# TensorE stages rolled into hardware loops, and 128 copies of a bias table in place of 32

**Profile.** The page is one execution under the profiler, slowest core; times in us unless marked ns, Lnnn a source line. Parts: engine busy times, 40 slices in busy tenths (PEclk is TensorE's granted clock), DMA queues, the critical chain, the costliest instruction groups (busy, mean ns, idle before and its releaser), DMA issues.

```text
span 2834.0 us, 58376 instructions
## 1 busy us (share of the span) xinstructions
PE 2789.3 (98%) x22948; PEld 2754.8 (97%) x22948; DVE 1662.4 (59%) x2140; ACT 1250.8 (44%) x1531; POOL 138.1 (5%) x181
## 2 busy tenths in 40 slices
PE   7999999999999999999999999999999999999998
PEld 7898999999999999999999999999999999999998
DVE  6666776666666545544555665555655555555444
ACT  5355554344434344433444554444444433344443
POOL 0102210000000000000113200000000000000000
PEclk9999999999999999999999999999999999999999
DMA  6534445555555555555554445555555555555555
GB/s 219 141 127 117 126 148 177 184 192 175 194 183 182 187 185 179 179 196 178 172 184 161 160 164 180 179 179 186 185 187 189 184 184 185 185 178 192 184 175 179
DMA packets 141578, 498.61 MB, mean 176 GB/s; under 512 B 17709, under 2 KB 20141, under 8 KB 141456
## 3 DMA queue, kind: packets, MB, share of 16 engines
q1 hardware_dynamic: 136832, 491.34, 51.1%
q0 software_dynamic: 4624, 5.45, 1.4%
HBM read 494.04 MB, written 2.62 MB: 175 GB/s over the span
## 4 chain that ended last, share of the span: by engine, by line
PE 92%; DVE 3%; ACT 2%; issue 1%; DMA 1%; DVEq 1%; ACTq 0%; SPq 0%
PE acc L1210 30%; PE acc L1212 29%; PE acc L1211 29%; DVE wlo L745 1%; ACT whi L425 1%; PE aux L1252 1%; PE aux L1243 1%; PE aux L1315 0%; PE aux L1313 0%; DMA h<-in_hT 0%; DMA raw<-in_wts 0%; PE aux L1307 0%; PE aux L1426 0%; PE aux L1321 0%; PE aux L1327 0%
## 5 line engine op out<-in xcount | busy, mean ns | idle before, releaser
L745 DVE TENSOR_TENSOR wlo<-raw,whi 128x1024 fp32r<-128x1024 f32 x926 | 1121.5, 1230 | 825.6 <-ACT whi L425 821.1
L1210 PE MATMUL acc<-xh,whi 128*128 128x256 f32 (+2 forms) x4976 | 1419.3, 285 | 22.8 <-DVE wlo L745 16.6
L1212 PE MATMUL acc<-xh,wlo 128*128 128x256 f32 (+2 forms) x4976 | 1405.3, 282 | 0.0
L1211 PE MATMUL acc<-xl,whi 128*128 128x256 f32 (+2 forms) x4976 | 1402.6, 282 | 0.0
L425 ACT ACTIVATE whi<-raw 128x1024 fp32r<-128x1024 f32 x926 | 953.6, 1053 | 840.2 <-PE acc L1212 786.5
L1210 PEld LDWEIGHTS acc<-xh,whi 128*128 128x128 f32 x4976 | 941.5, 189 | 30.3 <-issue 16.6
L1212 PEld LDWEIGHTS acc<-xh,wlo 128*128 128x128 f32 x4976 | 939.2, 189 | 0.0
L1211 PEld LDWEIGHTS acc<-xl,whi 128*128 128x128 f32 x4976 | 938.2, 189 | 0.6
L1210 PE MATMUL acc<-acth,whi 128*128 128x256 f32 x1408 | 396.7, 282 | 0.2 <-DVE wlo L745 0.2
L1212 PE MATMUL acc<-acth,wlo 128*128 128x256 f32 x1408 | 396.1, 281 | 0.0
L1211 PE MATMUL acc<-actl,whi 128*128 128x256 f32 x1408 | 396.0, 281 | 0.0
(11 more groups left out here) (277 smaller groups left out, 2356.7 us busy)
## 6 DMA issues: line engine op xcount, KB each, us to landing
raw<-in_wts SPq DMA_DIRECT2D x928, 512.0 KB, 4.2
h<-in_hT SPq DMA_DIRECT2D x4, 544.0 KB, 4.9
bias<-distances POOLq DMA_DIRECT2D x64, 32.0 KB, 3.4
out_T<-h SPq DMA_DIRECT2D x4, 512.0 KB, 3.5
bias<-in_rp POOLq DMA_DIRECT2D x16, 64.0 KB, 5.4
distances<-quads POOLq DMA_DIRECT2D x1, 512.0 KB, 12.4
bias<-in_rp POOLq DMA_DIRECT2D x8, 44.0 KB, 4.7
bias<-in_rp POOLq DMA_DIRECT2D x8, 42.0 KB, 4.6
```

Source lines behind the costliest of these rows:

```text
L745: dve.tensor_tensor(wlo[:, slot_of(at, j), :], raw[:, slot_of(at, j), :], whi[:, slot_of(at, j), :].bitcast(F32), ALU.subtract).then_inc(l ...
L1210: pe.matmul(dst, hi, x_hi(kt), start=kt == 0, stop=False)
L1211: pe.matmul(dst, hi, x_lo(kt), start=False, stop=False)
L1212: last = pe.matmul(dst, lo, x_hi(kt), start=False, stop=kt == chunks * per_chunk - 1)
```

**Timings so far.**

- time, median of 3: 2834.75 us (2834.43 to 2835.7)
- profiled execution: 2835.7 us, its span 2834.0 us
- granted TensorE clock: 0.999 of full speed
- PE busy: 2789.3 us (98%)
- VectorE busy: 1662.4 us (59%)
- ScalarE busy: 1250.8 us (44%)
- GpSimd busy: 138.1 us (5%)
- weight stream: 928 loads of 512.0 KB, median 4.2 us to landing
- code fetched by DMA: queue q8: 1.64 MB, q14: 0.18 MB
- bias loads of the second block: 64 of 32.0 KB, 3.4 us to landing

**Task.**

```python
# first block
return (jax.nn.silu(gc) * u) @ w_down                  # 5632 -> 2048
# second block: attention with a bias by distance
s_own = jnp.einsum('bhqd,bhkd->bhqk', qc, k_own) * scale
s_own = jnp.where(d_own >= 0, s_own + rel_table[:, rel_bucket(d_own)], NEG)
...
m = (g[:, :, 0] * (ya @ w_br_a) + g[:, :, 1] * (yb @ w_br_b) + g[:, :, 2] * (yc @ w_br_c))
h = h + m @ w_out
h = h + (jax.nn.silu(h_ @ w_gate) * (h_ @ w_up)) @ w_down   # h_ = rms_norm(h, norm_ffn)
```

**Change tried.** Three stages of TensorE's program that were written out (`down`, called twice, the merge and the output projection) become hardware loops, with 2, 4 and 4 turns. `down` does two groups in a turn. The same matmuls are issued in the same order, and the waits that stood at the first group alone are now made in every turn. On GpSimd the distance table is stored in 128 copies in place of 32, and a head's bias is loaded by two DMAs of 128 partitions in place of eight of 32. ScalarE, VectorE and SyncE keep their programs, save the semaphore value at which VectorE takes the bias as landed.

```diff
@@ -38,7 +38,6 @@
 MLA_QK = 192
 WINDOWS = (2, 4, 8, 16)
 DISTS = 2 * SEQ - 1
-COPIES = 32
 BUCKETS = 32
 
 
@@ -105,7 +104,7 @@
 def build(nc, hT, wts, vecs, ident, ones, tril, triu, cos_sin, rp, meta_b, na_mask, relT, onehot,
           neg, inv_count, out):
     NCH = wts.shape[0]
-    dist_dram = nc.dram_tensor("distances", (COPIES, HEADS, DISTS + 1), F32, kind="Internal").ap()
+    dist_dram = nc.dram_tensor("distances", (P, HEADS, DISTS + 1), F32, kind="Internal").ap()
     with ExitStack() as ctx:
         def sb(name, shape, dt=F32):
             return ctx.enter_context(nc.sbuf_tensor(name, shape, dt))
@@ -292,7 +291,6 @@
         assert AT_END.n + RING == NCH
         NCONST = 3 * 16
         NA_DMAS = 7
-        MOBA_LOADS = 2 * (P // COPIES) * 16
 
         def flat(ap):
             return ap.rearrange("p e n -> p (e n)")
@@ -344,7 +342,7 @@
             pool.dma_start(invc[:], inv_count).then_inc(tables_landed, 16)
 
             pool.wait_ge(dist_ready, 1)
-            pool.dma_start(dist_dram.rearrange("c h d -> h c d"), dist.unsqueeze(1).to_broadcast([HEADS, COPIES, DISTS + 1]))\
+            pool.dma_start(dist_dram.rearrange("c h d -> h c d"), dist.unsqueeze(1).to_broadcast([HEADS, P, DISTS + 1]))\
                 .then_inc(dist_stored, 16)
 
             pool.wait_ge(chunk_used, AT_QKV.n)
@@ -377,10 +375,9 @@
 
                 pool.wait_ge(bias_free, i + (HEADS + 1))
                 for t in range(2):
-                    for p in range(0, P, COPIES):
-                        pool.dma_start(bias2[p:p + COPIES, t, :],
-                                       bass.AP(dist_dram.tensor, i * (DISTS + 1) + (SEQ - 1 - t * P - p),
-                                               [[HEADS * (DISTS + 1) - 1, COPIES], [1, SEQ]])).then_inc(bias_landed, 16)
+                    pool.dma_start(bias2[:, t, :],
+                                   bass.AP(dist_dram.tensor, i * (DISTS + 1) + (SEQ - 1 - t * P),
+                                           [[HEADS * (DISTS + 1) - 1, P], [1, SEQ]])).then_inc(bias_landed, 16)
 
             pool.wait_ge(MOBA.s["done"], HEADS + 1)
             pool.dma_start(tril_s[:], tril).then_inc(tables_landed, 16)
@@ -1098,7 +1095,7 @@
                 for j in range(CD):
                     low_part(at, j)
                     if j == 0:
-                        scaled_scores(MOBA, i, bias2, (bias_landed, i * MOBA_LOADS + (16 * NA_DMAS * HEADS + MOBA_LOADS)))
+                        scaled_scores(MOBA, i, bias2, (bias_landed, i * 32 + (16 * NA_DMAS * HEADS + 32)))
                     elif j == 2:
                         probabilities(MOBA, i)
                     elif j == 5:
@@ -1405,10 +1402,11 @@
                     turn(Turn(start, i, 2 * CD, 2), False)
 
             def down(start, a0):
-                for k in range(4):
-
-                    group(start.past(k * CF, k), CF, x1(acth), x1(actl), SEQ,
-                          waits={0: (act_ready, a0 + 10), CF - 2: (act_ready, a0 + 11)} if k == 0 else {})
+                with pe.Fori(0, 2) as i:
+                    for k in range(2):
+
+                        group(shifted(Turn(start, i, 2 * CF, 2), k * CF, k), CF, x1(acth), x1(actl), SEQ,
+                              waits={0: (act_ready, a0 + 10), CF - 2: (act_ready, a0 + 11)})
 
             ffn(AT_FFN, Q0, META, NQ, 8)
             down(AT_DOWN, 0)
@@ -1481,14 +1479,14 @@
                     if ob < 3:
                         last.then_inc(block_done, 1)
                 last.then_inc(chunk_used, 1)
-            for i in range(4):
+            with pe.Fori(0, 4) as i:
                 for b, (yh, yl) in enumerate(((ybh, ybl), (ych, ycl))):
-                    at = AT_MERGE.past((2 * i + b) * (CD + CH), 2 * (2 * i + b))
+                    at = shifted(Turn(AT_MERGE, i, 2 * (CD + CH), 4), b * (CD + CH), 2 * b)
                     group(at, CD, x2(xh), x2(xl), SEQ)
-                    group(at.past(CD, 1), CH, x1(yh), x1(yl), SEQ)
-            for i in range(4):
-                group(AT_OUT2.past(i * CD, i), CD, x1(mh), x1(ml), SEQ,
-                      waits={j: (m_ready, j // 2 + 1) for j in range(0, CD, 2)} if i == 0 else {})
+                    group(shifted(at, CD, 1), CH, x1(yh), x1(yl), SEQ)
+            with pe.Fori(0, 4) as i:
+                group(Turn(AT_OUT2, i, CD, 1), CD, x1(mh), x1(ml), SEQ,
+                      waits={j: (m_ready, j // 2 + 1) for j in range(0, CD, 2)})
             ffn(AT_FFN2, 0, 0, SEQ, 16)
             down(AT_DOWN2, 11)
             pe.wait_ge(x_ready, 23)
```

**Estimate beforehand.** The prediction took TensorE to bound every stage the change touches, with store and loads off its path. Jumps added 0 to +0.8 us on 2834.75, giving 2834.9 us, between 2832.5 and 2841.

**Outcome.** Slower: a run takes 0.8% more time than it did.

| | before | after |
|---|---|---|
| time, median | 2834.59 us (2834.35 to 2835.7) | 2857.84 us (2855.09 to 2858.64) |
| profiled execution, and its span | 2835.7, 2834.0 us | 2855.93, 2854.3 us |
| granted TensorE clock, mean | 0.999 | 0.996 |
| PE busy | 2789.3 us | 2794.6 us |
| longest landing of a weight load, 95 to 155 us | 10.7 us | 29.5 us |

The changed kernel is slower: ratio 1.008, 95% interval 1.0067 to 1.0091, or 23 us. The two profiled executions are 20.2 us apart, so the traces show 20 of these 23 us.

What follows compares the result with a forecast made beforehand.

Steps and rivals of the forecast that it cites:

- the store: GpSimd's store of the distances: 128 copies for 32, four times the 512 KB that took 12.4 us, about 50 us, off PE's path.
- the mask behind it on the queue: Mask load after the store: first masked bias slides from 125.2 to about 165 us, still before first use at 211.1.
- even twice that landing time stays hidden: Weight loads: they land in 3.7 us; with 2.83 us a chunk and a ring four deep, twice that costs nothing.
- 2.83 us a chunk: Pace at which weight chunks are used: 24 matmuls at 8.49 per us.
- each of the eight new jumps: Jumps back in down, merge and output projection: at most 0.1 us each, 0.8 us for eight.
- its strongest rival: Longer bodies (44 and 24 chunks): all eight jumps wait 3.7 us for code, adding 30 us, 2864 us; slower overall: 0.15.
- Less fetched code: TensorE's unrolled groups turned into loops: nothing to gain from shorter code.
- two loads in place of eight: Bias loads of a head: landing a few us earlier, worth nothing, as they lie off PE's path.

**Why the prediction was wrong.**

The forecast was no change, 2834.9 us with a range up to 2841; the kernel took 2857.84 us beside 2834.59.

**The main cause: one 2 MB store that lasts 46.7 us starves the ring of weight loads.** With 128 copies alone, stored by one DMA, the kernel took 2850.51 us beside 2834.31, 16.2 us more. With the same 128 copies stored by four DMAs set apart it took 2835.28 us, ratio 1.0001 (0.9991 to 1.001). The forecast did see the store: it estimated 50 us for it, and was right on that, and right that the mask behind it on the queue comes later and still in time. The step that failed was the next one: weight loads land in 3.7 us, so "even twice that landing time stays hidden" behind a ring of four. The landing time was not doubled but grew to 29.5 us, because the loads in flight beside the store share what it leaves of the engines for as long as it lasts. In the kernel before, the three loads issued from 101 to 112 us, beside its short store, already took 6.4, 8.0 and 10.7 us, which the median of 3.7 hides. The forecast also reckoned with 2.83 us a chunk, the pace of the down projections, where the stage beside the store uses one in about 4.6. The rate could be read from the kernel before. From 104 to 108 us, inside its 12.4 us store, it moved:

```profile
q0 software_dynamic: 48, 0.20, 48.2%
q1 hardware_dynamic: 72, 0.26, 18.5%
```

(packets, MB, share of the 16 engines; q0 is GpSimd's store, q1 the weights). The changed kernel in the same 4 us:

```profile
q0 software_dynamic: 50, 0.20, 47.7%
q1 hardware_dynamic: 72, 0.26, 17.2%
```

The weights get 0.26 MB in 4 us beside either store, or 512 KB in about 8 us. Later in the long store the rate was a little higher: ScalarE took up the chunks at 125.6, 131.9, 138.1 and 144.4 us, one in 6.3 us. The stage uses a chunk in about 4.6 us (13 loads were issued in the 60 us from 95 to 155 before). Over 12.4 us the stream falls short by about one chunk, and the ring of four covers that; over 46.7 us it gets 6 or 7 chunks through where it needs 10, and PE stops. From 125 to 150 us the changed kernel's PE was busy for 13.35 of 25 us, with 73 matmuls where the kernel before had 165.

**The clock took part of it.** Over 100 to 200 us PE's idle time grew from 2.7 to 14.8 us, 12.1 us of the 15.0 us by which the first down projection starts late. The other 3 us go to slow running. In the changed kernel:

```profile
125.00:150.00 25.00, 13.35 (x73) 12.25 (x74) 11.38 (x21) 9.44 (x17) 0.00 (x0) 0.71 0.63 148
```

the granted clock is 0.71 in the mean, between its levels of 1.2 and 2.4 GHz, after PE had stood idle for want of weights. An estimate from these rows: at the 165 matmuls in 22.36 busy us of the kernel before, 13.35 busy us would make 98 or 99, so 73 are some 25 too few, or 3.4 us. The forecast priced no such thing, since it saw no stall.

**The second cause: the jump back of a turn of 44 chunks.** The forecast charged each of the eight new jumps at most 0.1 us, from an existing loop with turns of 16 chunks. For six of them that was right: the merge (24 chunks a turn) and the output projection (8) ran as before, 584 matmuls in 70 us. For the two in `down` it was wrong: PE stood for 2.2 to 2.5 us at each, and ran on at a lower clock after the second. The loops alone took 2840.70 us beside 2834.31, 6.4 us more. The step that failed was to carry the price of a jump over to a body nearly three times as long as the one it was read from. The forecast did name this as its strongest rival, but as if it would hit all eight at 3.7 us each, 30 us in sum; it hits only the long bodies, and a measured stall is 2.2 to 2.8 us. That the rival's 2864 us lies near the measured 2857.84 is chance, since most of the loss is the store's. That it is the length was shown on the merge: with 4 turns of 24 chunks it was free, with 2 turns of 48 the kernel took 2838.34 us, 4.0 more, with a stall of 2.8 us and the second turn's code fetched anew (10 packets of 16 KB), where the short turns fetched 1 in three turns.

The Trainium skill, Runtime: NRT & Kernel Launch, section "Instruction fetch mechanics", gives TensorE an instruction memory of 128 KiB, 2048 instructions, and says that a taken branch to code outside of the current window of two pages of 16 KiB forces a fetch before execution can go on. The runs agree with the size and with the stall: a chunk is 24 matmuls and 24 weight loads, so the turns that were kept have up to 1152 of them and those that stalled 2112 and 2304, on either side of 2048. They do not agree with the window of two pages, which at the section's 256 instructions a page is 512 instructions (an estimate from its figures): turns of 1152 were kept. Where between 24 and 44 chunks the bound lies was not measured.

**What was right.** The copies and the loops gain nothing that can be told from none: with the two causes taken out (down written out, the store in four parts, all else as changed) the kernel took 2836.66 us beside 2834.94, ratio 1.0003 (0.9994 to 1.0013). Less fetched code (82 packets in that kernel in place of 100) and two loads in place of eight lay off PE's path. That kernel's profiled execution still lost 2.8 us ahead of the first down projection, at a load that took 16.8 us beside the last of the four stores.

**What to carry to other kernels.**

A DMA that shares the engines with a stream must be judged by how long it lasts against what the ring holds, not by its bytes: read the stream's rate beside a short one in the trace, take it from what the stage uses, and multiply by the duration of the long one; if the ring doesn't cover that, split the transfer and set its parts apart, and look in the trace for whether each part is covered. The price of a jump back holds only for bodies that the engine can keep: count the instructions of a turn, weight loads too, and look in the code queue for whether a second turn is fetched again. A stall that leaves TensorE idle for 2 us can cost 3.8, as the clock may follow.

**What the runs showed of the hardware.**

- A packet of the store from SBUF to DRAM holds an engine far longer than a packet of the weight loads of about the same size. From 104 to 108 us in the changed kernel, 47.7% of 16 engines for 4 us over 50 packets is 0.61 us each; 17.2% over 72 packets is 0.15 us each (averages, a few tiny packets counted in). The engines were about 65% busy in all while the weight loads starved. What makes these packets slow (a source of eight partitions, each read 128 times, or the write to DRAM) was not tried. The store's 47.7% is 7.6 engines' worth, an estimate that would fit eight of the sixteen engines held all the time, one for each partition of the source, while loads spread over all sixteen wait for those eight; no view names the engine of a packet, so this is not shown.
- TensorE keeps the code of a loop of 24 chunks, over 1152 instructions, from one turn to the next, and jumps back in it with no gap in its matmuls; a loop of 44 or 48 chunks is fetched anew in each turn (9 or 10 packets of 16 KB) and stalls for 2.2 to 2.8 us.
- Idle times of the same length were not always followed by the lower clock: with the loops alone the granted clock stayed at 1.00 after a stall of 2.42 us, and was 0.79 over the 8 us around one of 2.52 us. In the changed kernel it stayed at 1.00 after a stall of 2.23 us at the first down's jump, and in the kernel with down written out and the store in four parts it fell to 0.89 over 190 to 200 us, after an idle time of 2.23 us. What decides is open.
